# A two-layer hybrid attention encoder on eight cores: rotations that sum from PSUM, a moved filler, and a rearranged last norm

### What does this kernel compute?

```python
def rmsnorm(x, g):
    return x * lax.rsqrt(jnp.mean(x * x, axis=-1, keepdims=True) + RMS_EPS) * g

def rope(t, pos):                       # branch B only, queries and keys
    cos, sin = ...                      # of pos * inv_freq
    t1, t2 = t[..., :half], t[..., half:]
    return jnp.concatenate([t1 * cos - t2 * sin, t2 * cos + t1 * sin], axis=-1)

for l in range(DEPTH):                  # 2 layers, SEQ 1024, D_MODEL 1024
    h = rmsnorm(x, norm_g[l])
    qa, ka, va, za, qb, kb, vb, zb, ga, gb = jnp.split(h @ w_in[l], split_idx, axis=-1)
    ya = chunked_relbias_attention(qa, ka, va, rel_bias[l])      # 8 heads of 64, 8 chunks to the left
    ya = (ya * silu(za)) @ w_a_out[l]
    yb = sliding_window_sink_gqa(rope(qb), rope(kb), vb, sinks[l])  # 8 query heads, 2 key heads
    yb = (yb * silu(zb)) @ w_b_out[l]
    x = x + (sigmoid(ga) * ya + sigmoid(gb) * yb) @ w_out[l]
return rmsnorm(x, final_g)
```

### What was edited?

Five things are edited. (1) In `rope` the sine product is written over its source in PSUM, and the two closing operations read one operand there; the buffers `rs` are gone. (2) The pieces of the last pair's keys are spread over steps 18 to 21 instead of 18 to 20, and its two query pieces both lie in steps 26 and 27. (3) `gated_lo` is made one step later in the order, behind the sums of the outputs. (4) In the last norm the squares come scaled by 1/D, three of the four partial sums and EPS are added ahead of the last square, the gain is multiplied in ahead of the root, and the scaling by the root is shared by VectorE (576 columns) and ScalarE (448 columns, which ScalarE also sends out). (5) The filler products near the start are 5, 4 and 1 instead of 6, 6 and 1, and the wait for the last gates of layer 1 stands before the fourth branch product instead of the first.

```diff
-spread(0, k_pieces(0, 3), 18, 20)
-spread(0, q_pieces(3, [0]), 21, 21)
+spread(0, k_pieces(0, 3), 18, 21)
 spread(0, v_pieces(0, 1, [4, 5, 6, 7]), 22, 25)
-spread(0, q_pieces(3, [1]), 26, 27)
+spread(0, q_pieces(3), 26, 27)
...
 # SyncE
-            for half in range(2):
-                sp.wait_ge(fin_y, half + 1)
-                cols = slice(half * D // 2, (half + 1) * D // 2)
-                sp.dma_start(out[:, cols], y_fin[:, cols]).then_inc(out_s, 16)
+            sp.wait_ge(fin_y, 1)
+            sp.dma_start(out[:, 0:FIN], y_fin[:, 0:FIN]).then_inc(out_s, 16)
...
 # GpSimd
+            def last_root():
+                _, (t,), sq = ROOTS[-1]
+                means = [part_sq[:, DEPTH, t, c:c + 1] for c in range(4)]
+                pool.wait_ge(sq_done, sq - 1)
+                for c in range(2):
+                    pool.tensor_tensor(means[c + 1], means[c + 1], means[c], ALU.add).then_inc(pw_in, 1)
+                    pool.wait_ge(pw_in, ROOT1 + c + 1)
+                pool.tensor_scalar(means[2], means[2], EPS, 1.0, ALU.add, ALU.mult).then_inc(pw_in, 1)
+                pool.wait_ge(pw_in, ROOT1 + 3)
+                pool.wait_ge(sq_done, sq)
+                pool.tensor_tensor(means[3], means[3], means[2], ALU.add).then_inc(pw_in, 1)
+                pool.wait_ge(pw_in, ROOT1 + 4)
+                pool.tensor_tensor(rstd[:, DEPTH, t:t + 1], means[3], neg_half, ALU.pow).then_inc(pw_done, 1)
...
 # TensorE
-            keep_busy(6)
+            keep_busy(5)
             h_transposes(0, 0)
-            keep_busy(6)
+            keep_busy(4)
             h_transposes(0, 1)
...
-            pe.wait_ge(g2_out, len(G2))
...
                 pe.wait_ge(zy_done, 2 * HP + 4 * br + 4)
+                if (c, br) == (1, 1):
+                    pe.wait_ge(g2_out, len(G2))
...
 # ScalarE
+            act.wait_ge(gained, 4)
+            act.wait_ge(pw_done, len(BY_POWER))
+            act.activation(y_fin[:, FIN:D], y_fin[:, FIN:D], copy, scale=rstd[:, DEPTH, QT[1][0]:QT[1][0] + 1]).then_inc(fin_a, 1)
+            act.wait_ge(fin_a, 1)
+            act.dma_start(out[:, FIN:D], y_fin[:, FIN:D]).then_inc(out_s, 16)
...
 # VectorE, rope
-                both = [v[:, 0:nt * wide * HALF] for v in rotated(n)]
-                for dst, tb in zip(both, (cos_t, sin_t)):
-                    dve.tensor_tensor(dst.rearrange("p (m g c) -> p m g c", m=nt, c=HALF), ps,
+                turned_by = rotated(n)[:, 0:nt * wide * HALF].rearrange("p (m g c) -> p m g c", m=nt, c=HALF)
+                for dst, tb in zip((turned_by, ps), (cos_t, sin_t)):
+                    dve.tensor_tensor(dst, ps,
                                       tb[:, t0:t0 + nt, :].unsqueeze(2).to_broadcast([P, nt, wide, HALF]),
                                       ALU.mult).then_inc(rope_m, 1)
...
-                c4, s4 = [v.rearrange("p (g t c) -> p g t c", t=2, c=HALF) for v in both]
-                dve.tensor_tensor(c4[:, :, 0, :], c4[:, :, 0, :], s4[:, :, 1, :], ALU.subtract)
-                dve.tensor_tensor(c4[:, :, 1, :], c4[:, :, 1, :], s4[:, :, 0, :], ALU.add).then_inc(rope_o, 1)
+                c5, s5 = [v.rearrange("p m (g t) c -> p m g t c", t=2) for v in (turned_by, ps)]
+                dve.tensor_tensor(c5[:, :, :, 0, :], c5[:, :, :, 0, :], s5[:, :, :, 1, :], ALU.subtract)
+                dve.tensor_tensor(c5[:, :, :, 1, :], c5[:, :, :, 1, :], s5[:, :, :, 0, :], ALU.add).then_inc(rope_o, 1)
...
 # VectorE, steps: behind y_add of the step
+                    if l == 0:
+                        for b in GATED_AT.get(s - 1, ()):
+                            gated_lo(b)
                     if 0 <= s < len(units):
                         maxes(units[s])
...
-                    else:
-                        for b in GATED_AT.get(s, ()):
-                            gated_lo(b)
...
 # VectorE, the end: behind each residual sum, and after the root
+                dve.tensor_tensor(y_fin[:, 256 * c:256 * c + 256], xv, g_row[:, 256 * c:256 * c + 256],
+                                  ALU.mult).then_inc(gained, 1)
...
-            for half in range(2):
-                cols = slice(half * D // 2, (half + 1) * D // 2)
-                dve.scalar_tensor_tensor(out=y_fin[:, cols], in0=x_tile(1, t)[:, cols], scalar=rstd[:, DEPTH, t:t + 1],
-                                         in1=g_row[:, cols], op0=ALU.mult, op1=ALU.mult).then_inc(fin_y, 1)
+            dve.wait_ge(gained, 4)
+            dve.tensor_scalar(y_fin[:, 0:FIN], y_fin[:, 0:FIN], rstd[:, DEPTH, t:t + 1], None, ALU.mult).then_inc(fin_y, 1)
```

More of the change, by code:

```diff
@@ L53 @@
 BY_POWER = [i for i, root in enumerate(ROOTS) if root[0] != 1]
-def parts_in(l):
-    return (1, 2, 4)[l]
 SW = (LEFT["A"] + 1) * P
@@ L330 @@
 BIAS_BUFS = 2
+FIN = 576
 BRANCH_ORDER = ((0, 0), (1, 0), (0, 1), (1, 1), (2, 0), (2, 1), (3, 0), (3, 1))
@@ L403, in build @@
         rc = [[at(f"rc0{i}", [P, 512], F32, 80 + 4 * i) for i in range(2)], [at("rc1", [P, 256], F32, 100)]]
-        rs = [[at(f"rs0{i}", [P, 512], F32, 82 + 4 * i) for i in range(2)], [at("rs1", [P, 256], F32, 186.5)]]
         ya = at("ya", [P, HP, NB], F32, 178)
@@ L461, in build @@
          qk_done, sk_done, mx_done, ex_done, ri_done, pr_done, tr_done, ph_done, pl_done, av_done, y_half, y_mid, y_done,
-         zy_done, yg_h, yg_l, g_done, sig_done, yo_done, mm_done, mt_ps, mg_h, mg_l, o_done, x_new, fin_y) = [
+         zy_done, yg_h, yg_l, g_done, sig_done, yo_done, mm_done, mt_ps, mg_h, mg_l, o_done, x_new, gained, fin_y, fin_a) = [
              sem(n) for n in (
@@ L467, in build @@
                  "qk_done sk_done mx_done ex_done ri_done pr_done tr_done ph_done pl_done av_done y_half y_mid y_done "
-                 "zy_done yg_h yg_l g_done sig_done yo_done mm_done mt_ps mg_h mg_l o_done x_new fin_y").split()]
+                 "zy_done yg_h yg_l g_done sig_done yo_done mm_done mt_ps mg_h mg_l o_done x_new gained fin_y fin_a").split()]
         OUT0_LATE = range(NW - 4, NW)
@@ L565, in rotated @@
             l = PIECES[n].l
-            return [v[l][(ROPE_NO[n] if l == 0 else 0) % len(v[l])] for v in (rc, rs)]
+            return rc[l][(ROPE_NO[n] if l == 0 else 0) % len(rc[l])]
         def rows_of(u):
@@ L825, in masks, with root @@
                 assert n_masks[0] == MASK_STEPS
[L827 to L833, removed]
-                pool.wait_ge(sq_done, sq)
[L835 to L842, removed]
+            def root(i):
+                _, (t,), sq = ROOTS[i]
+                pool.wait_ge(sq_done, sq)
+                ms = ssq[:, 0, t:t + 1]
+                pool.tensor_scalar(ms, part_sq[:, 0, t, 0:1], 1 / D, EPS, ALU.mult, ALU.add).then_inc(pw_in, 1)
+                pool.wait_ge(pw_in, i + 1)
+                pool.tensor_tensor(rstd[:, 0, t:t + 1], ms, neg_half, ALU.pow).then_inc(pw_done, 1)
+            def last_root():
[11 more added lines that the diff above has]
+                pool.tensor_tensor(rstd[:, DEPTH, t:t + 1], means[3], neg_half, ALU.pow).then_inc(pw_done, 1)
             def corners(h):
@@ L878, in _ @@
             masks()
[L879 to L882, removed]
+            for i in range(ROOT1):
+                root(i)
             pool.wait_ge(pad_in, 16)
@@ L919, in _ @@
             steps(1)
-            inverse_root(len(ROOTS) - 1)
+            last_root()
         @block.tensor
@@ L1004, in turn @@
                         mm = pe.transpose(turned(n)[:, cb, j * P:j * P + P],
-                                          rotated(n)[0][:, j * wide + cb * P:j * wide + cb * P + P], ident[:, :])
+                                          rotated(n)[:, j * wide + cb * P:j * wide + cb * P + P], ident[:, :])
                 mm.then_inc(rt_ps, 1)
@@ L1268, in squares @@
                 act.activation(junk[l][:, n_squares[0] % 2, 0:cols], x_tile(min(l, 1), t)[:, c0:c0 + cols], ACT.Square,
-                               accum_out=part_sq[:, l, t, part:part + 1]).then_inc(sq_done, 1)
+                               scale=D ** -0.5 if l == DEPTH else 1.0, accum_out=part_sq[:, l, t, part:part + 1]).then_inc(sq_done, 1)
             def root(i):
@@ L1780, in _ @@
             steps(0)
+            for b in GATED_AT[STEPS[0] - 1]:
+                gated_lo(b)
             dve.wait_ge(zy_done, 2 * HP)
@@ L1843, in _ @@
                 dve.tensor_tensor(xv, o_psum(1, c)[:, 0:256], xv, ALU.add).then_inc(x_new, 1)
-            inverse_root(ROOT1 + 5)
-            dve.wait_ge(gain_in, 16)
-            for half in range(2):
-                cols = slice(half * D // 2, (half + 1) * D // 2)
-                dve.scalar_tensor_tensor(out=y_fin[:, cols], in0=x_tile(1, t)[:, cols], scalar=rstd[:, DEPTH, t:t + 1],
-                                         in1=g_row[:, cols], op0=ALU.mult, op1=ALU.mult).then_inc(fin_y, 1)
+                if c == 0:
+                    dve.wait_ge(gain_in, 16)
+                dve.wait_ge(x_new, len(O_UNITS[0]) + c + 1)
```

(5 more changed lines are left out.)

### What did one profiled run look like?

How to read it: one execution, slowest core, us unless ns; L and a number is a source line. 1 busy time by engine, 2 the same in 40 slices (tenths; PEclk the granted TensorE clock), 3 DMA queues, 4 the chain that set the end, 5 groups by cost and what they waited for, 6 DMA issues and landing times.

```text
span 743.2 us, 12426 instructions; the slowest of 8 cores (741.1 to 743.2 us)
## 1 busy us (share of the span) xinstructions
PE 725.3 (98%) x4810; PEld 691.9 (93%) x4810; DVE 379.5 (51%) x898; ACT 279.7 (38%) x670; POOL 360.2 (48%) x333
## 2 busy tenths in 40 slices
PE   9999999999999999999999999999999999999996
PEld 7999999999998999999999999999888899978885
DVE  4955776676889887677311101112156325573421
ACT  5544765656554545454101101101312324443201
POOL 2544786565866348768554550760881025331000
PEclk9999999999999999999999999999999999999999
DMA  8433215102121032121222220324534045596870
GB/s 245 152 107 123 88 56 159 67 29 78 56 82 51 27 117 78 55 65 59 80 63 86 66 77 29 116 83 135 205 114 149 1 126 183 177 310 228 252 228 29
DMA packets 26075, 82.31 MB, mean 111 GB/s; under 512 B 3969, under 2 KB 4737, under 8 KB 26018
## 3 DMA queue, kind: packets, MB, share of 16 engines
q1 hardware_dynamic: 26018, 81.52, 33.9%
HBM read 79.76 MB, written 5.82 MB: 115 GB/s over the span
## 4 chain that ended last, share of the span: by engine, by line
PE 87%; DVE 8%; ACT 3%; issue 2%; POOL 0%; DVEq 0%; POOLq 0%; ACTq 0%
PE acc L925 20%; PE acc L926 20%; PE acc L927 20%; PE acc L986 7%; PE acc L966 3%; PE acc L1066 2%; PE acc L1053 2%; PE acc L1249 2%; PE acc L1238 2%; PE acc L938 2%; DVE pt L1684 1%; PE acc L1028 1%; PE acc L1029 1%; DVE rc L1632 1%; PE acc L1041 1%
## 5 line engine op out<-in xcount | busy, mean ns | idle before, releaser
L925 PE MATMUL acc<-hTb,w_hi 128*128 128x320 f32 x576 | 178.9, 311 | 0.0
L926 PE MATMUL acc<-hTb,w_hi 128*128 128x320 f32 x576 | 178.0, 309 | 0.0
L927 PE MATMUL acc<-hTb,w_lo 128*128 128x320 f32 x576 | 178.0, 309 | 0.0
L804 POOL TENSOR_TENSOR w_lo<-w_raw,w_hi 128x1024 fp32r<-128x1024 f32 x59 | 146.1, 2477 | 5.2 <-ACT w_hi L1281 0.9
L798 POOL TENSOR_SCALAR w_hi<-w_raw 128x1024 fp32r<-128x1024 f32 x52 | 56.8, 1092 | 122.2 <-DMA w_raw<-weights 122.2
L926 PEld LDWEIGHTS acc<-hTb,w_hi 128*128 128x128 f32 x576 | 108.2, 188 | 0.0
L925 PEld LDWEIGHTS acc<-hTb,w_hi 128*128 128x128 f32 x576 | 108.2, 188 | 0.0
L927 PEld LDWEIGHTS acc<-hTb,w_lo 128*128 128x128 f32 x576 | 108.1, 188 | 0.0
L871 POOL TENSOR_SCALAR s<-s,small 128x640 f32<-128x640 f32 (+1 forms) x48 | 37.6, 783 | 86.1 <-DVE small L1672 85.9
L855 POOL TENSOR_TENSOR bm<-bias,pad_f 128x640 f32<-128x640 f32 (+1 forms) x48 | 74.4, 1550 | 0.9
L925 PE MATMUL acc<-w_hi,hTb 128*128 128x256 f32 (+1 forms) x216 | 66.6, 309 | 0.3 <-DVE qb L1599 0.3
(11 more groups left out here) (225 smaller groups left out, 1570.4 us busy)
## 6 DMA issues: line engine op xcount, KB each, us to landing
w_raw<-weights SPq DMA_DIRECT2D x94, 512.0 KB, 4.7
wy_raw<-weights SPq DMA_DIRECT2D x12, 512.0 KB, 7.0
bias<-bias_dram SPq DMA_DIRECT2D x16, 320.0 KB, 4.9
xt<-x SPq DMA_DIRECT2D x8, 512.0 KB, 11.9
wo_raw<-weights SPq DMA_DIRECT2D x6, 512.0 KB, 8.9
bias_dram<-ext_dram SPq DMA_DIRECT2D x1, 2560.0 KB
xr<-x SPq DMA_DIRECT2D x5, 512.0 KB, 9.4
wx_raw<-weights SPq DMA_DIRECT2D x4, 512.0 KB, 10.0
```

Of the source, the lines that this page charges most:

```text
L804: pool.tensor_tensor(lo, raw, hi.bitcast(F32), ALU.subtract).then_inc(lo_pool, 1)
L925: pe.matmul(dst, stat[0], mov[0], start=first, stop=False)
L926: pe.matmul(dst, stat[0], mov[1], start=False, stop=False)
L927: return pe.matmul(dst, stat[1], mov[0], start=False, stop=last)
```

### What were the times without the change?

| | |
|---|---|
| median of three runs | 745.46 us |
| the profiled execution: time, span of the slowest core | 744.94 us, 743.2 us |
| spans of the eight cores | 741.1 to 743.2 us |
| granted TensorE clock, mean of each core | 0.997 to 0.998 |
| TensorE busy | 725.3 us (98%) |
| VectorE, ScalarE, GpSimd busy | 379.5, 279.7, 360.2 us |
| instructions | 12426 |
| DMA | 82.31 MB, mean 111 GB/s |

### What was predicted before the run?

The prediction took TensorE as the bound and summed 3.8 + 0.5 + 0.4 + 0.9 + 0.3 = 5.9 us of gains, gave back 0.6 us, and reached 745.5 - 5.3 = 740.2 us, between 738.0 and 742.8 us.

### Did it help?

Change in run time: -1.3%.

The changed kernel took 0.987 of the time before, 95% interval 0.9853 to 0.9888: with 745.63 us before (median of four runs) some 736 us, 9.7 us less (8.4 to 11.0). The forecast was 740.2 us, between 738.0 and 742.8.

What follows compares the result with a forecast made beforehand.

Steps and rivals of the forecast that it cites:

- The bound: TensorE, busy for 725.3 of 743.2 us; only its gaps, first microseconds and tail can shrink, some 18 us in all.
- The duration after the change: Closing operations of wide rotations on VectorE: 420 ns each with one operand in PSUM, instead of 1265 and 751 ns.
- I count 3.8 of the 5.3 us: Transposes' seven waits for the rotations, 5.3 us: 3.8 us gained, the rest lost where a wait is shorter than the saving.
- Keeping the last gates' wait out of the first branch product: Branch products no longer begin with the 0.7 us wait for the last gates; counted as 0.5 us gained.
- the low parts together with the evener spread: Moved low parts and the evener spread of keys and queries, counted together as 0.3 us gained.
- The give-back of 0.6 us: VectorE's other work stands close behind the shortened waits, so 0.6 us of the summed gain is given back.
- The fillers: One filler product fewer before the first transposes is worth 0.5 us if the operand is there; counted as 0.4 us.
- The tail: After the last product: fewer additions, scaling off the chain, last passes on two engines, against a second queue's issue; 0.9 us net.
- The strongest way to the slower side: Sine product written in place in PSUM is slow, 1 us more per rotation, TensorE waits for all twelve: 755 us; slower 0.03.

### Why was the prediction too small?

The kernel gained 9.7 us where 5.3 us were forecast. The main cause is the rotations: with them alone changed the kernel gained some 5.6 us, because their closing operations no longer stood still beside GpSimd (1.26 to 1.76 us before in the seven operations that did, 0.42 us at most after).

**The bound was right.** The forecast took TensorE as the bound, and its gaps, the start and the tail as all that can shrink. But for three fillers TensorE's products stayed as they were, and the gain lies in gaps, the start and the tail.

**The duration after the change was right, its cause was not in the forecast.** The forecast read that the closing operations of the rotations would take 420 ns with one operand in PSUM, from the multiplication that reads PSUM beside them; they take 420 and 414 ns for 128x256 elements, and 281 and 279 for 128x128. But it took the means of before, 1265 and 751 ns, for what two SBUF operands cost and did not name GpSimd. The means were mixtures: of the 24 closing operations 17 took 0.27 to 0.42 us before as well, and seven took 1.26 to 1.76 us. The forecast had each of the four wide rotations save 1.2 us; on the profiled core they saved 1.2, 2.2, nothing and 1.3 us. So the right duration rests partly on luck: the edit happens to remove a stall that the forecast did not see.

The cause is that VectorE and GpSimd stand in each other's way in SBUF. Before the change a closing operation with both operands in SBUF took 0.28 or 0.41 us alone, and up to 1.76 us beside an operation of GpSimd that reads SBUF, ending 0.1 to 0.3 us behind it. With one operand in PSUM it ran at full speed beside the same operation; and with GpSimd's operation cut to one column it ran at 0.43 us with both operands in SBUF. The Trainium skill, "SBUF — State Buffer", in "SBUF: two separate sides", says that VectorE and GpSimd share one pair of SBUF ports under an exclusive lock, that a VectorE operation with two SBUF inputs needs it against a GpSimd operation that reads SBUF, and that the loser blocks for the whole of the other's instruction. These traces agree, with 1.71 us beside a GpSimd operation of 2.37 us and 0.42 us with one operand in PSUM.

**The term that failed: "I count 3.8 of the 5.3 us".** With the rotations alone changed, TensorE gained 5.0 us in layer 0 and 0.5 us more in layer 1 on the median core, and the kernel went from 745.0 to some 739.5 us. On the profiled core before, which had the whole wait in layer 1, that is 1.0 + 4.0 + 1.35 = 6.35 us. The forecast took the listed 5.3 us as a ceiling and gave up 1.5 us of them where a wait is shorter than what its rotation saves. The list fell by 4.3 us only, from 5.3 to 1.0, and still TensorE gained more than 5.3 us, for two reasons. First, a wait in that list is the idle time between two products as the profile draws them, and it draws a product longer than the engine needs until the next one can start. The kernel before, timeline of TensorE in a stretch without waits:

```profile
431.02 0.31 PE L925 MATMUL acc<-hTb,w_hi 128*128 128x320 f32 x1
431.17 0.31 PE L926 MATMUL acc<-hTb,w_hi 128*128 128x320 f32 x1
431.32 0.31 PE L927 MATMUL acc<-hTb,w_lo 128*128 128x320 f32 x1
```

One starts each 0.145 us and is drawn 0.31 us long, so some 0.15 us of each wait counts as busy; for the five waits for rotations that went away altogether that is 0.8 us. Second, a late rotation held up more than the transposes. Behind the longest stall in the kernel before, VectorE made its next operand late too, and TensorE waited again (timeline of the kernel before):

```profile
237.34 1.76 DVE L1633 TENSOR_TENSOR rc<-rc,rs 128x256 f32<-128x256 f32 x1
...
239.13 1.39 DVE L1599 TENSOR_TENSOR qb<-acc,qb 64x512 fp32r<-64x512 f32 x2
...
240.67 0.36 PE L925 MATMUL acc<-w_hi,hTb 128*128 128x256 f32 x1 [0.27 <-DVE qb L1599]
```

This wait too is gone with the rotations alone changed (0.5 us by the starts), as is a pause of 0.3 us behind the rotation in layer 1, and products behind a wait start up to 0.06 us later each than after none. Together with the 4.3 and 0.8 us that makes up most of the 6.35. TensorE's busy time fell by 2.4 us: the three fillers account for some 1.5 us (2.93 us for six), the rest fits waits that were drawn as busy.

**The small moves were booked too low.** Keeping the last gates' wait out of the first branch product was counted at 0.5 us, the low parts together with the evener spread at 0.3 us. With these two waits moved and nothing else the kernel took 742.4 to 743.2 us instead of 745.0; TensorE's starts gained 1.0 us at the gates and 1.15 us at the low parts. The waits view of the kernel before had the gates at 0.7 us and the wait at the end of layer 0's steps at 0.8 us:

```profile
PE acc L1073 <- DVE yb L1693: 0.8, 1, 0.8
```

This one, for an output sum that came behind a low part of 1.65 us on VectorE, was not counted on its own.

**The give-back of 0.6 us did not come from where it was expected.** The forecast expected VectorE's other work to take back 0.6 us. It took nothing back: the 5.0 us of layer 0 stand unchanged for the next 350 us. On three cores of the changed kernel, the profiled one among them, 0.7 to 1.5 us of layer 1's gain were lost to a wait for a head's bias, which is sent behind a step's weights. The timeline of that core, GpSimd and VectorE:

```profile
650.07 0.45 POOL L849 TENSOR_TENSOR bias<-bias,corner 128x128 f32<-128x128 f32 x1 [10.22 <-DMA bias<-bias_dram]
650.31 0.58 DVE L1698 TENSOR_TENSOR h_f<-acc,h_f 64x128 f32<-64x128 f32 x2
650.60 1.55 POOL L856 TENSOR_TENSOR bm<-bias,pad_f 128x640 f32<-128x640 f32 x1
...
652.32 0.82 DVE L1661 CUSTOM_DVE_ANT_0 s<-acc,bm 128x640 f32<-128x640 f32 x1 [1.42 <-POOL bm L856]
```

The bias lands, GpSimd adds to it twice, and only then can VectorE read the scores and TensorE reuse their bank. With the bias issued ahead of the weights that wait was gone on all eight cores, but the kernel was not faster (736.4 to 737.8 us, beside 735.8 to 736.7).

**The start and the tail.** The fillers were counted at 0.4 us. At 45 us the median core of the changed kernel is 0.4 us ahead, but cores of one run differ by 1.1 to 2.5 us there, in two of four kernels with fewer fillers the gain is not seen, and one with all its fillers shows 0.4 us too, so it stays open. The tail was counted at 0.9 us; from the last product's start to the end it is 7.0 to 7.8 us in the traces with the old norm and 6.1 to 6.8 with the new one, about 0.9 us between their middles, and 0.5 us between the median cores of the kernels before and changed. The arithmetic gained more: from the sum of the last square to the end of the last scaling it took 3.18 us on every core before and 1.73 us after. But from there to the end of the span it took 2.5 to 3.2 us with the old norm and 2.9 to 3.7 us with the new one, in which a second queue sends half of the output; what makes that stretch longer no run separates. The timeline of the changed kernel's end:

```profile
730.29 0.19 POOL L841 TENSOR_TENSOR small<-small 128x1 f32<-128x1 f32 x1 [2.77 <-ACT junk L1268]
730.56 0.55 POOL L843 TENSOR_TENSOR small<-small 128x1 f32<-128x1 f32 x1
731.14 0.52 DVE L1858 TENSOR_SCALAR y_fin<-y_fin,small 128x576 f32<-128x576 f32 x1 [1.08 <-POOL small L843]
731.20 0.67 ACT L1483 ACTIVATE y_fin<-y_fin,small 128x448 f32<-128x448 f32 x1 [1.06 <-POOL small L843]
```

Between the last square and the root one addition is left of four operations, and the two halves of the scaling run side by side.

**What the forecast did not see: the edits act on each other.** The other steps for keys and queries seem to bring nothing (+0.1 us from 45 to 195 us). In both kernels that have them with the rotations in SBUF, 1.3 us are lost from 195 to 217 us, where the first rotation stands beside two operations of GpSimd in the trace. No run moved these pieces alone; last norm, fillers and steps together, without the rest, measured 1.000 of the kernel before, and putting the rotations alone back cost the changed kernel some 7 us, where changing them alone brought some 5.6.

The measured parts on the median core, stretch by stretch, add up to -0.4 + 0.1 - 5.0 - 1.15 - 0.5 - 1.0 - 0.5 = -8.45 us, beside 8.3 us between the two profiled spans. Beside the forecast's terms: rotations 5.5 us where 3.8 were counted, the last gates 1.0 for 0.5, the fillers 0.4 for 0.4, the tail 0.5 for 0.9, low parts and spread together 1.05 for 0.3, and no give-back where 0.6 us were counted. The comparison of all runs gives 9.7 us (8.4 to 11.0). The two profiled executions are only 8.2 us apart (744.94 and 736.7 us), one below the median before and one above the median after, so no trace shows where the rest comes from.

**The strongest way to the slower side** was a slow product written over its source in PSUM, with 1 us more for each rotation. It did not happen: that product takes 415 to 690 ns, where the one into SBUF took 405 to 682.

### What carries over to other kernels?

Where VectorE has an operation with two SBUF operands on the path and GpSimd works at the same time, compare its longest with its shortest duration: 0.28 and 1.68 us for 128x128 elements was a stall beside GpSimd here, and leaving one operand in PSUM removed it. In a kernel bound by TensorE, price a wait by how far the starts of its products move and not by the idle time listed: here they moved 0.15 us or more further for each wait that went. Then look up every wait in the list that stands near a moved instruction. Judge an edit that only shifts work between steps together with what it is shifted beside.

### What did the runs show of the hardware?

The block between VectorE and GpSimd works in both directions. In the kernel before, GpSimd's subtraction took 2.82 us where VectorE had begun first with an operation that reads two operands from SBUF, and mostly 2.41 us otherwise; that operation of VectorE, behind one of GpSimd, took 1.65 instead of 0.84 us. Timeline of the kernel before, at the end of layer 0's steps:

```profile
336.90 1.05 POOL L798 TENSOR_SCALAR w_hi<-w_raw 128x1024 fp32r<-128x1024 f32 x1
336.96 1.65 DVE L1708 SCALAR_TENSOR_TENSOR yg_lo<-ya,yg_hi 128x640 fp32r<-128x640 f32 x1 [1.07 <-ACT yg_hi L1395]
338.03 2.82 POOL L804 TENSOR_TENSOR w_lo<-w_raw,w_hi 128x1024 fp32r<-128x1024 f32 x1
```

The operation of GpSimd that holds VectorE up here, from 336.90 to 337.95, has only one SBUF input, so one was enough on its side. And the first 45 us of one program differed by 1.1 to 2.5 us between the cores of a run, which is more than some of the edits are worth.
